# Later modulation chunks in column strips of 128 over the whole contraction

## Chip, cores and metric

The kernel runs on one core of a Trainium2 chip. The metric is the device time of one execution in microseconds, the median of several. TensorE multiplies and turns, VectorE, ScalarE and GpSimd (POOL) compute, and SyncE (SP) issues most DMAs; the engines have queues of their own and meet only at semaphores.

## What is computed

One step of a streaming encoder layer for 1024 prompt frames and 64 sample frames, model width 1024. The part that matters is the modulation, a vector-by-matrix product for each of the two conditioning vectors:

```python
def adaln_modulation(c, w, b):
    m = jnp.einsum('bd,de->be', jax.nn.silu(c), w) + b
    shift, scale, gate = jnp.split(m, 3, axis=-1)

# per layer
shift, scale, gate = adaln_modulation(c, w_ada_mix, b_ada_mix)      # 1024 x 3072
h = LN0(x) * (1 + scale) + shift
mix = retention and stick-breaking attention of h @ w_in            # 1024 x 3584
x = LN(alpha * x + gate * mix @ w_out)
shift, scale, gate = adaln_modulation(c, w_ada_ffn, b_ada_ffn)      # 1024 x 3072
x = LN(alpha * x + gate * hierarchical_moe(LN0(x) * (1 + scale) + shift))
```

## The kernel before

The two modulation products have 6144 columns together and are computed in twelve chunks of 512. The first four (shift and scale of the mixer) are needed at once and are done at the start; the change doesn't touch them. The other eight, i = 0 to 7 (chunk j = 4 + i), are spread among the input projections and written as rows to `mod_rows` in DRAM, from where a much later stage reads them back.

The input projection has seven groups of 512 columns of `w_in` (g = 0 to 6). A group is nine tokens' tiles of up to 128 rows, and a tile is 24 matmuls of 128x512 (eight slices of the contraction, each as high x high, high x low and low x high). A step k is one tile. All engines walk the same list `events`, which fixes their order: in front of a projection the splitting of the next tile of x and of the next weights into high and low parts, then `proj`, then the `turn` (four transposes of rotated queries or keys), then the modulation's events. `ada_at` puts the products of chunk i at the end of step 1, 2, 4, 6, 8, 10, 12 and 14. ("adasum", i) follows one step later, ("adaout", i) two steps later.

The parts of one chunk:

- SyncE, `load_ada` (L708 to L719): the 2 MB of weights into one of two buffers, when its former chunk is done, and one DMA of the 512 bias values to two partitions, when the row buffer is free.
- TensorE, "ada" (L1057 to L1069): eight matmuls of the 128x32 operand `silu_wide` (the two conditioning vectors in columns 0 and 1, zeros behind) with 128x512 weights. Slice c of the contraction goes to the column strip `32 * (c % 4)` of the array and so to 32 PSUM partitions of bank 5. Each strip ends with the sum over two of the eight slices.
- ScalarE, "ada" (L1487): copies the bank to `ada_acc` in SBUF.
- TensorE, "adasum" (L1051): one matmul with `row_of_tile`, 128x2, adds up the four strips, into bank 6 or 4.
- VectorE, "adaout" (L1851): adds the bias (and 1 for the scale's chunks) to the two rows of 512, into `row_out`.
- ScalarE, "adaout" (L1481): issues the DMA of the two rows to `mod_rows`.

An fp32 matmul is recorded as two passes, so eight matmuls are x16 in the profile. L876 is the line of the helper `mm`, L990 the turn, L1817 and L1824 the rope on VectorE, L1397 the copy of a turned tile, L1478 and L1849 the splitting of weights.

Of the kernel before, what the change touches and what calls it, by code (L numbers as in the profile page):

```python
# [15 lines left out]
ALU = mybir.AluOpType  # L16
# [7 lines left out]
P = 128  # L24
# [107 lines left out]
def stream_step(nc, a):  # L132
# [5 lines left out]
    with ExitStack() as ctx:  # L138
# [128 lines left out]
        last_before_kh = 5  # L267
        ada_rows = view(r_sq + C_END - C_MAIN, 2048)
        silu_wide = view(r_sq + C_END - C_MAIN + 2048, KC, 32)
        bias_row = view(r_sq + C_END - C_MAIN, 2, 512)  # L270
        row_out = view(r_sq + C_END - C_MAIN + 1024, 2, 512)
        ada_acc = view(r_b + 17408, 512)
        win, win_low = [[t[:, 4096 * i:4096 * i + 4096].rearrange("p (k n) -> p k n", k=KC) for i in range(2)]
                        for t in (projected_f["win"], projected_s["win_low"])]
        win_high = [projected_s[n][:].rearrange("p (k n) -> p k n", k=KC) for n in ["win_high"] * 6 + ["win_high_6"]]
# [50 lines left out]
        s_adap, s_adae, s_adat, s_mod = [sem(n) for n in  # L326
            ("first_ada_ready", "first_ada_copied", "first_ada_turned", "modulation_ready")]
        s_bias = [sem(f"bias_row_in{i}") for i in range(2)]
        s_acc, s_rsum, s_rowo = sem("ada_products"), sem("ada_summed"), sem("mod_row_ready")
        s_modw = [sem(f"mod_row_out{i}") for i in range(2)]  # L330
        s_sq = sem("sb_squares")
        s_lt, s_leA, s_leD = sem("x_turned"), sem("hT_by_act"), sem("hT_by_dve")
# [135 lines left out]
        for k, (g, t, ch) in enumerate(steps):  # L468
            if k == STEPS_BEFORE[4]:
                for i in range(ret_i, 36 + 1):  # L470
                    events.append(("ret", i))
                ret_i = 37
            if k + 1 in STEPS_BEFORE[1:7]:
                for c in range(KC):
                    split_event("w", g + 1, c)
            if g == 0 and t + 1 < TILES:
                split_event("x", t + 1, None)
            if k == STEPS_BEFORE[4]:
                events.append(("retfin",))
            if k == 0:  # L480
                events += [("h_turn", 1), ("h_turn", 2)]
            events.append(("proj", k))
            if g in (0, 5):
                lag.append((k, g, t))
            while lag and (k - lag[0][0] >= 2):
                _, g2, t2 = lag.pop(0)
                events.append(("turn", turn_no, g2, t2))
                turn_no += 1
            for name, later in (("adaout", 2), ("adasum", 1), ("ada", 0)):
                if k - later in ada_at:  # L490
                    events.append((name, ada_at[k - later]))
            if 0 <= k - STEPS_BEFORE[5] - 2 < TILES:
                events.append(("ret_turn", k - STEPS_BEFORE[5] - 2))
            if STEPS_BEFORE[2] + 2 <= k < STEPS_BEFORE[4]:
                for _ in range(2):
                    if ret_i <= 36:
                        if ret_i < 36 and ret_i % 4 == 0:
                            events.append(("turn", turn_no, 1, ret_i // 4))
                            turn_no += 1
                        events.append(("ret", ret_i))  # L500
                        if k + 1 < STEPS_BEFORE[4]:
                            ret_within.setdefault(k + 1, []).append(ret_i)
                        ret_i += 1
# [184 lines left out]
        def _(sp):  # L688
# [19 lines left out]
            def load_ada(j):  # L708
                if j < 6:
                    sp.wait_ge(s_adap, 4)  # L710
                else:
                    sp.wait_ge(s_adaq, max(n for n in range(j - 4) if ada_of[n] == ada_of[j - 4]) + 1)
                sp.dma_start(ada_m[ada_of[j - 4]], ada_src(j)).then_inc(s_adaM[ada_of[j - 4]], 16)
                if j < 6:
                    sp.wait_ge(s_adat, 4)
                else:
                    sp.wait_ge(s_rowo, j - 5)
                b = (b_ada_mix if j < 6 else b_ada_ffn)[0:1, (j % 6) * 512:(j % 6 + 1) * 512]
                sp.dma_start(bias_row[0:2, j % 2], b.to_broadcast([2, 512])).then_inc(s_bias[j % 2], 16)  # L719

            load_win(0)
            sp.dma_start(rot, consts[:, C_MAIN:C_END]).then_inc(s_rot, 16)
# [52 lines left out]

            sp.wait_ge(s_pv, NG - 4)
            for i in range(2):
                sp.wait_ge(s_modw[i], 16 * 4)
            sp.wait_ge(s_vo, 16 * TILES)

            def mod_row(ada, s, part):
# [90 lines left out]
        def _(pe):  # L872
# [166 lines left out]
            for ev in events:  # L1039
# [5 lines left out]
                elif ev[0] == "proj" and ev[1] > 0:  # L1045
                    proj(ev[1])
                elif ev[0] == "turn":
                    turn(*ev[1:])
                elif ev[0] == "ret_turn":
                    ret_turn(ev[1])  # L1050
                elif ev[0] == "adasum":  # L1051
                    i = ev[1]
                    pe.wait_ge(s_acc, i + 1)
                    if i >= 2:
                        pe.wait_ge(s_rowo, i - 1)
                    mm(bank(6 - 2 * (i % 2))[0:2, :], row_of_tile, ada_acc, start=True, stop=True).then_inc(s_rsum, 1)
                elif ev[0] == "ada":  # L1057
                    i = ev[1]
                    j = 4 + i
                    pe.wait_ge(s_adaM[ada_of[i]], 16 * ada_nth[i])  # L1060
                    if i >= 1:
                        pe.wait_ge(s_acc, i)
                    else:
                        pe.wait_ge(s_leA, 12)
                        pe.wait_ge(s_leD, 12)
                    for c in range(KC):
                        q = 32 * (c % 4)
                        last = mm(bank(5)[q:q + 32, :], silu_wide[:, c, :], ada_m[ada_of[i]][:, c, :], start=(c < 4), stop=(c >= 4))
                    last.then_inc(s_adaq, 1)  # L1069
                elif ev[0] == "ret" and not any(ev[1] in inside for inside in ret_within.values()):  # L1070
                    ret(ev[1])
# [291 lines left out]
        def _(act):  # L1363
# [35 lines left out]
            for ev in events:  # L1399
                if ev[0] == "h_turn":  # L1400
                    h_modulated(ev[1])
                elif ev[0] == "proj":
# [25 lines left out]
                    elif g == 3:  # L1428
                        c0, cw = Q_CHUNKS[ch]
                        if (t, ch) == (0, 0):  # L1430
                            act.wait_ge(s_rowo, 8)
                            for m in s_modw:
                                act.wait_ge(m, 64)
                        A(sqT[:, t, c0:c0 + cw], b[:, 0:cw], ACT.Copy).then_inc(s_freeA, 1)
                    elif g == 4:
                        act.wait_ge(s_proj, k + 1)
# [44 lines left out]
                elif ev[0] == "adaout":  # L1481
                    i = ev[1]
                    j = 4 + i
                    act.wait_ge(s_rowo, i + 1)
                    act.dma_start(mod_rows[j // 6, 0:2, (j % 6) * 512:(j % 6 + 1) * 512],
                                  row_out[0:2, i % 2]).then_inc(s_modw[i % 2], 16)
                elif ev[0] == "ada":  # L1487
                    i = ev[1]
                    act.wait_ge(s_adaq, i + 1)
                    if i >= 1:  # L1490
                        act.wait_ge(s_rsum, i)
                    A(ada_acc, bank(5), ACT.Copy).then_inc(s_acc, 1)
                elif ev[0] == "ret":
                    i = ev[1]
                    if i < 36:
# [201 lines left out]
        def _(dve):  # L1697
# [95 lines left out]
            for ev in events:  # L1793
# [57 lines left out]
                elif ev[0] == "adaout":  # L1851
                    i = ev[1]
                    j = 4 + i
                    dve.wait_ge(s_rsum, i + 1)
                    dve.wait_ge(s_bias[j % 2], 16 * (i // 2 + 1))
                    if i >= 2:
                        dve.wait_ge(s_modw[i % 2], 16 * (i // 2))
                    done(STT(row_out[0:2, i % 2], bank(6 - 2 * (i % 2))[0:2, :], 1.0 if j in (8, 9) else 0.0,
                             bias_row[0:2, j % 2], ALU.add, ALU.add), s_rowo, i + 1)
                elif ev[0] == "ret":  # L1860
                    if ev[1] < 36:
                        ret(ev[1])
# [499 lines left out]
```

## Time and profile before

| | us |
|---|---|
| median of 3 runs | 1352.38 (1347.73 to 1352.79) |
| the profiled execution | 1350.93 |
| its span in the profile | 1348.9 |
| TensorE busy | 1278.0 |
| VectorE busy | 745.0 |
| ScalarE busy | 557.8 |
| GpSimd busy | 275.9 |

The time of an execution is some 2 us longer than the span from its first to its last recorded instruction. Busy shares are means over the whole span. A matmul's recorded duration is longer than the time until the next one starts, since matmuls are pipelined; what one costs is read from start to start.

### The profile page before, as it was taken

The page shows a single profiled execution, that of the slowest core. Times are in us where ns is not written, and L with a number is a line of the kernel's source. Part 1 is how long each engine was busy: PE and PEld are TensorE (multiplying, and loading weights), DVE is VectorE, ACT ScalarE, POOL GpSimd, SP SyncE. Part 2 cuts the span into 40 slices and gives each one's busy share as a digit, 9 for nine tenths or more (in the row PEclk, how much of TensorE's full clock was granted, in tenths as well). Part 3 has the DMA queues.
Part 4 walks back from the last instruction along what each step waited for, and adds up shares of the span by engine and source line. Part 5 has one row for each costly group of instructions (what it writes and reads, how often), then busy time and mean ns, then how long its engine had stood idle before and what let it go on. Part 6 is the DMA issues. An engine that isn't in the chain of part 4 may idle for free.

```text
span 1348.9 us, 20046 instructions
## 1 busy us (share of the span) xinstructions
PE 1278.0 (95%) x7289; PEld 993.5 (74%) x7290; DVE 745.0 (55%) x1032; ACT 557.8 (41%) x791; POOL 275.9 (20%) x431
## 2 busy tenths in 40 slices
PE   4899999899999989999999979999999999999984
PEld 2666678898888856666688768888888888888851
DVE  5734232324422066667678874558897242458648
ACT  0432022333213155566534353447775332457522
POOL 0123320001200056666422120000000000000053
PEclk9999999899999999999999999999999999999997
DMA  9953320102031162121433469669999251649774
GB/s 332 336 187 124 129 71 1 63 1 79 0 102 36 48 199 64 33 63 33 159 117 125 168 232 367 233 247 357 398 399 384 83 212 62 249 165 396 287 249 163
DMA packets 138920, 234.55 MB, mean 174 GB/s; under 512 B 57472, under 2 KB 59080, under 8 KB 138856
## 3 DMA queue, kind: packets, MB, share of 16 engines
q1 hardware_dynamic: 128584, 196.42, 40.9%
q0 software_dynamic: 6496, 23.60, 5.1%
q10 hardware_dynamic: 3776, 13.67, 2.5%
q8 instruction: 42, 0.69, 0.2%
q14 instruction: 22, 0.18, 0.0%
HBM read 197.98 MB, written 35.68 MB: 173 GB/s over the span
## 4 chain that ended last, share of the span: by engine, by line
PE 66%; DVE 6%; POOL 4%; issue 3%; DMA 2%; ACT 1%; DVEq 0%; SPq 0%; POOLq 0%; ACTq 0%
PE psum L876 60%; POOL arena L2252 3%; PE psum L1110 2%; PE psum L1319 2%; DMA raw_even<-in_w_e_down 1%; PE psum L1325 1%; DVE arena L2191 1%; DVE arena L2190 1%; DVE arena L2183 1%; DVE arena L2182 1%; PE psum L990 0%; DMA arena<-expert_rows,smalls 0%; DMA h_rows<-arena 0%; DVE low_even L2132 0%; PE psum L1213 0%
## 5 line engine op out<-in xcount | busy, mean ns | idle before, releaser
L876 PE MATMUL psum<-arena 128*64 128x128 f32 (+10 forms) x1540 | 170.9, 360 | 24.9 <-DMA arena<-in_w_ada_mix 16.1
L876 PE MATMUL psum<-win_high,x_high 128*128 128x512 f32 x416 | 166.3, 400 | 1.8 <-DVE win_low L1849 1.8
L876 PE MATMUL psum<-high,h_high 128*128 128x512 f32 x416 | 162.5, 391 | 4.2 <-DVE h_low L2137 4.2
L876 PE MATMUL psum<-high,h_low 128*128 128x512 f32 x416 | 162.6, 391 | 0.0
L876 PE MATMUL psum<-win_low,x_high 128*128 128x512 f32 (+1 forms) x416 | 161.6, 391 | 0.0
L876 PEld LDWEIGHTS psum<-arena 128*64 128x64 f32 (+4 forms) x1540 | 86.2, 140 | 101.7 <-issue 70.6
L876 PE MATMUL psum<-win_high,x_low 128*128 128x512 f32 x384 | 149.8, 390 | 0.0
L2132 DVE TENSOR_TENSOR low_odd<-raw_odd,high 128x2048 fp32r<-128x2048 f32 x48 | 107.9, 2287 | 37.4 <-ACT high L1625 37.2
L2132 DVE TENSOR_TENSOR low_even<-raw_even,high 128x2048 fp32r<-128x2048 f32 x48 | 107.9, 2287 | 37.0 <-ACT high L1625 36.7
L1959 DVE TENSOR_TENSOR_SCAN arena<-arena,psum 128x512 f32<-128x512 f32 (+3 forms) x112 | 108.4, 1004 | 18.7 <-ACT arena L1569 18.6
L876 PEld LDWEIGHTS psum<-win_high,x_high 128*128 128x128 f32 x416 | 78.1, 188 | 33.3 <-issue 10.7
L2252 POOL TENSOR_TENSOR arena<-arena 128x512 f32<-128x512 f32 (+4 forms) x116 | 96.8, 835 | 9.3
L876 PEld LDWEIGHTS psum<-high,h_high 128*128 128x128 f32 x416 | 78.5, 189 | 20.7 <-issue 4.4
L1625 ACT ACTIVATE high<-raw_even 128x2048 fp32r<-128x2048 f32 x48 | 89.4, 1910 | 7.4 <-ACT arena L1670 5.3
L1625 ACT ACTIVATE high<-raw_odd 128x2048 fp32r<-128x2048 f32 x48 | 89.2, 1911 | 6.1 <-ACT arena L1670 6.1
L876 PEld LDWEIGHTS psum<-high,h_low 128*128 128x128 f32 x416 | 78.5, 189 | 16.3
L2298 POOL COPY smalls<-smalls 128x1 int32 x26 | 6.8, 261 | 405.6 <-PE psum L1319 399.9
L876 PEld LDWEIGHTS psum<-win_low,x_high 128*128 128x128 f32 (+1 forms) x416 | 75.6, 182 | 15.3
L876 PE MATMUL psum<-high,a_high 128*128 128x512 f32 x208 | 83.5, 402 | 2.4
L876 PEld LDWEIGHTS psum<-win_high,x_low 128*128 128x128 f32 x384 | 72.1, 188 | 15.5
L876 PE MATMUL psum<-low_even,h_high 128*128 128x512 f32 x208 | 81.6, 392 | 0.0
L876 PE MATMUL psum<-low_odd,h_high 128*128 128x512 f32 x208 | 80.9, 389 | 0.0
(287 smaller groups left out, 2282.1 us busy)
## 6 DMA issues: line engine op xcount, KB each, us to landing
raw_even<-in_w_e_gate SPq DMA_DIRECT2D x8, 2048.0 KB, 11.0
raw_even<-in_w_e_up SPq DMA_DIRECT2D x8, 2048.0 KB, 17.0
raw_even<-in_w_e_down SPq DMA_DIRECT2D x8, 2048.0 KB, 15.8
raw_odd<-in_w_e_gate SPq DMA_DIRECT2D x8, 2048.0 KB, 10.5
raw_odd<-in_w_e_up SPq DMA_DIRECT2D x8, 2048.0 KB, 16.9
raw_odd<-in_w_e_down SPq DMA_DIRECT2D x8, 2048.0 KB, 16.1
win<-in_w_in SPq DMA_DIRECT2D x7, 2048.0 KB, 8.0
expert_rows<-arena ACTq DMA_DIRECT2D x26, 512.0 KB, 6.2
```

Of the source, the lines that this page charges most:

```text
L876: pe_last[0] = nc.tensor.matmul(*x, **y)
L1110: last = nc.tensor.transpose(turned_weights(s)[0:r, a_, j * P:(j + 1) * P], weight[:, s % 3, a_, j * P:j * P + r], ident)
L1319: last = nc.tensor.transpose(psum[1][:, c // 4, (c % 4) * P:(c % 4 + 1) * P], hg[:, c * P:(c + 1) * P], ident)
L1325: last = nc.tensor.transpose(bank(at)[:, (f - f0) * P:(f - f0 + 1) * P], an[:, f * P:(f + 1) * P], ident)
L1625: A(chunk(high_w, c), chunk(raw_w[k], c), ACT.Copy).then_inc(s_wH, 1)
L1959: V.tensor_tensor_scan(out, out, floor, init, ALU.mult, ALU.max).then_inc(s_scan, 1)
L2132: TT(chunk(low_w[k], c), chunk(raw_w[k], c), chunk(high_w, c).bitcast(F32), ALU.subtract).then_inc(s_wL, 1)
L2182: done(TT(x, psum[2 * (t % 2)][0:r].rearrange("p a c -> p (a c)"), rows8[0:r, int(t == LAST)], ALU.mult), s_gated, t + 1)
L2183: done(STT(x, x1c[t][0:r], ALPHA, x, ALU.mult, ALU.add, accum_out=fin_nm[0:r, t:t + 1]), s_cacc, t + 1)
L2190: done(STT(x, x, fin_nm[0:r, v:v + 1], rows8[0:r, 2], ALU.add, ALU.mult), s_cg, v + 1)
L2191: STT(x, x, ln_rstd[0:r, v:v + 1], rows8[0:r, 3], ALU.mult, ALU.add).then_inc(s_cy, 1)
L2252: G.tensor_tensor(weight[:, s % 3, a_, 0:w], p[:, lo + 1:513], p[:, lo:512], ALU.subtract).then_inc(s_wm, 1)
```

## The change

Each of the four column strips now takes 128 of the chunk's 512 columns and runs over all eight slices of the contraction. So a chunk has 32 matmuls of 128 columns, with `silu_wide` loaded for each, and bank 5 holds the finished sums: the rows of strip q in its partitions 32 q and 32 q + 1. The summing matmul, ScalarE's copy, `ada_acc` and two semaphores go. VectorE's add reads bank 5 directly, as 128 partitions x 128 columns, and stands one step earlier, in front of the next projection. The bias arrives as four DMAs, each with 128 values to 32 partitions, and two DMAs, one per conditioning vector, write a chunk's rows. The next chunk's products wait for the add.

```diff
--- before.py
+++ after.py
@@ -267,9 +267,8 @@
         last_before_kh = 5
         ada_rows = view(r_sq + C_END - C_MAIN, 2048)
         silu_wide = view(r_sq + C_END - C_MAIN + 2048, KC, 32)
-        bias_row = view(r_sq + C_END - C_MAIN, 2, 512)
-        row_out = view(r_sq + C_END - C_MAIN + 1024, 2, 512)
-        ada_acc = view(r_b + 17408, 512)
+        bias_row = view(r_sq + C_END - C_MAIN, 2, 128)
+        row_out = view(r_sq + C_END - C_MAIN + 1024, 2, 128)
         win, win_low = [[t[:, 4096 * i:4096 * i + 4096].rearrange("p (k n) -> p k n", k=KC) for i in range(2)]
                         for t in (projected_f["win"], projected_s["win_low"])]
         win_high = [projected_s[n][:].rearrange("p (k n) -> p k n", k=KC) for n in ["win_high"] * 6 + ["win_high_6"]]
@@ -326,7 +325,7 @@
         s_adap, s_adae, s_adat, s_mod = [sem(n) for n in
             ("first_ada_ready", "first_ada_copied", "first_ada_turned", "modulation_ready")]
         s_bias = [sem(f"bias_row_in{i}") for i in range(2)]
-        s_acc, s_rsum, s_rowo = sem("ada_products"), sem("ada_summed"), sem("mod_row_ready")
+        s_rowo = sem("mod_row_ready")
         s_modw = [sem(f"mod_row_out{i}") for i in range(2)]
         s_sq = sem("sb_squares")
         s_lt, s_leA, s_leD = sem("x_turned"), sem("hT_by_act"), sem("hT_by_dve")
@@ -479,6 +478,8 @@
                 events.append(("retfin",))
             if k == 0:
                 events += [("h_turn", 1), ("h_turn", 2)]
+            if k - 1 in ada_at:
+                events.append(("adaout", ada_at[k - 1]))
             events.append(("proj", k))
             if g in (0, 5):
                 lag.append((k, g, t))
@@ -486,7 +487,7 @@
                 _, g2, t2 = lag.pop(0)
                 events.append(("turn", turn_no, g2, t2))
                 turn_no += 1
-            for name, later in (("adaout", 2), ("adasum", 1), ("ada", 0)):
+            for name, later in (("ada", 0),):
                 if k - later in ada_at:
                     events.append((name, ada_at[k - later]))
             if 0 <= k - STEPS_BEFORE[5] - 2 < TILES:
@@ -715,8 +716,9 @@
                     sp.wait_ge(s_adat, 4)
                 else:
                     sp.wait_ge(s_rowo, j - 5)
-                b = (b_ada_mix if j < 6 else b_ada_ffn)[0:1, (j % 6) * 512:(j % 6 + 1) * 512]
-                sp.dma_start(bias_row[0:2, j % 2], b.to_broadcast([2, 512])).then_inc(s_bias[j % 2], 16)
+                for q in range(4):
+                    b = (b_ada_mix if j < 6 else b_ada_ffn)[0:1, (j % 6) * 512 + q * P:(j % 6) * 512 + (q + 1) * P]
+                    sp.dma_start(bias_row[32 * q:32 * q + 32, j % 2], b.to_broadcast([32, P])).then_inc(s_bias[j % 2], 16)
 
             load_win(0)
             sp.dma_start(rot, consts[:, C_MAIN:C_END]).then_inc(s_rot, 16)
@@ -775,7 +777,7 @@
 
             sp.wait_ge(s_pv, NG - 4)
             for i in range(2):
-                sp.wait_ge(s_modw[i], 16 * 4)
+                sp.wait_ge(s_modw[i], 32 * 4)
             sp.wait_ge(s_vo, 16 * TILES)
 
             def mod_row(ada, s, part):
@@ -1048,24 +1050,19 @@
                     turn(*ev[1:])
                 elif ev[0] == "ret_turn":
                     ret_turn(ev[1])
-                elif ev[0] == "adasum":
-                    i = ev[1]
-                    pe.wait_ge(s_acc, i + 1)
-                    if i >= 2:
-                        pe.wait_ge(s_rowo, i - 1)
-                    mm(bank(6 - 2 * (i % 2))[0:2, :], row_of_tile, ada_acc, start=True, stop=True).then_inc(s_rsum, 1)
                 elif ev[0] == "ada":
                     i = ev[1]
                     j = 4 + i
                     pe.wait_ge(s_adaM[ada_of[i]], 16 * ada_nth[i])
                     if i >= 1:
-                        pe.wait_ge(s_acc, i)
+                        pe.wait_ge(s_rowo, i)
                     else:
                         pe.wait_ge(s_leA, 12)
                         pe.wait_ge(s_leD, 12)
                     for c in range(KC):
-                        q = 32 * (c % 4)
-                        last = mm(bank(5)[q:q + 32, :], silu_wide[:, c, :], ada_m[ada_of[i]][:, c, :], start=(c < 4), stop=(c >= 4))
+                        for q in range(4):
+                            last = mm(bank(5)[32 * q:32 * q + 32, 0:P], silu_wide[:, c, :],
+                                      ada_m[ada_of[i]][:, c, q * P:(q + 1) * P], start=(c == 0), stop=(c == KC - 1))
                     last.then_inc(s_adaq, 1)
                 elif ev[0] == "ret" and not any(ev[1] in inside for inside in ret_within.values()):
                     ret(ev[1])
@@ -1430,7 +1427,7 @@
                         if (t, ch) == (0, 0):
                             act.wait_ge(s_rowo, 8)
                             for m in s_modw:
-                                act.wait_ge(m, 64)
+                                act.wait_ge(m, 128)
                         A(sqT[:, t, c0:c0 + cw], b[:, 0:cw], ACT.Copy).then_inc(s_freeA, 1)
                     elif g == 4:
                         act.wait_ge(s_proj, k + 1)
@@ -1482,14 +1479,10 @@
                     i = ev[1]
                     j = 4 + i
                     act.wait_ge(s_rowo, i + 1)
-                    act.dma_start(mod_rows[j // 6, 0:2, (j % 6) * 512:(j % 6 + 1) * 512],
-                                  row_out[0:2, i % 2]).then_inc(s_modw[i % 2], 16)
-                elif ev[0] == "ada":
-                    i = ev[1]
-                    act.wait_ge(s_adaq, i + 1)
-                    if i >= 1:
-                        act.wait_ge(s_rsum, i)
-                    A(ada_acc, bank(5), ACT.Copy).then_inc(s_acc, 1)
+                    cols = slice((j % 6) * 512, (j % 6 + 1) * 512)
+                    for q in range(2):
+                        act.dma_start(mod_rows[j // 6, q, cols].rearrange("(q n) -> q n", q=4),
+                                      row_out[q:P:32, i % 2]).then_inc(s_modw[i % 2], 16)
                 elif ev[0] == "ret":
                     i = ev[1]
                     if i < 36:
@@ -1851,12 +1844,12 @@
                 elif ev[0] == "adaout":
                     i = ev[1]
                     j = 4 + i
-                    dve.wait_ge(s_rsum, i + 1)
-                    dve.wait_ge(s_bias[j % 2], 16 * (i // 2 + 1))
+                    dve.wait_ge(s_adaq, i + 1)
+                    dve.wait_ge(s_bias[j % 2], 64 * (i // 2 + 1))
                     if i >= 2:
-                        dve.wait_ge(s_modw[i % 2], 16 * (i // 2))
-                    done(STT(row_out[0:2, i % 2], bank(6 - 2 * (i % 2))[0:2, :], 1.0 if j in (8, 9) else 0.0,
-                             bias_row[0:2, j % 2], ALU.add, ALU.add), s_rowo, i + 1)
+                        dve.wait_ge(s_modw[i % 2], 32 * (i // 2))
+                    done(STT(row_out[:, i % 2], bank(5)[:, 0:P], 1.0 if j in (8, 9) else 0.0,
+                             bias_row[:, j % 2], ALU.add, ALU.add), s_rowo, i + 1)
                 elif ev[0] == "ret":
                     if ev[1] < 36:
                         ret(ev[1])
```

## Rows read from the trace of the kernel before

**Rows 1.** The page: the span, TensorE's busy time, the chain that ended last.
```profile
span 1348.9 us, 20046 instructions
...
PE 1278.0 (95%) x7289; PEld 993.5 (74%) x7290; DVE 745.0 (55%) x1032; ACT 557.8 (41%) x791; POOL 275.9 (20%) x431
...
PE 66%; DVE 6%; POOL 4%; issue 3%; DMA 2%; ACT 1%; DVEq 0%; SPq 0%; POOLq 0%; ACTq 0%
```

**Rows 2.** VectorE's add by its line: count, least/median/longest ns, first and last start.
```profile
L1858 DVE SCALAR_TENSOR_TENSOR arena<-psum,arena x8: 678/679/680, 86.0 to 179.4; 2x512 f32<-2x512 f32 x8
```

**Rows 3.** Stretches: length, busy us (instructions) of PE, PEld, DVE, ACT, POOL; clock; DMA; GB/s.
```profile
157.00:181.00 24.00, 24.00 (x108) 16.32 (x108) 6.51 (x10) 1.13 (x2) 8.36 (x8) 1.00 0.08 28
241.00:247.00 6.00, 1.86 (x12) 1.31 (x10) 5.22 (x9) 4.52 (x9) 0.00 (x0) 0.86 0.77 267
```

**Rows 4.** Waits in us, times, longest: TensorE's from 60 to 310, VectorE's from 66 to 182.
```profile
PE psum L876 <- ACT smalls L1397: 4.2, 1, 4.2
PE psum L876 <- DVE win_low L1849: 1.1, 1, 1.1
...
DVE smalls L1817 <- PE psum L876: 56.1, 14, 5.9
```

**Rows 5.** Timeline of TensorE (start, us): a turn, the summing product of chunk 1, a projection.
```profile
84.40 0.60 PE L990 MATMUL psum<-smalls 128*128 128x128 f32 x4
84.94 1.02 PE L876 MATMUL psum<-arena,smalls 128*2 128x512 f32 x2
85.89 0.50 PE L876 MATMUL psum<-win_high,x_high 128*128 128x512 f32 x1
86.22 0.40 PE L876 MATMUL psum<-win_low,x_high 128*128 128x512 f32 x1
```

**Rows 6.** Timeline of TensorE: a turn followed directly by a projection.
```profile
199.08 0.60 PE L990 MATMUL psum<-smalls,arena 128*128 128x128 f32 x4
...
199.75 0.39 PE L876 MATMUL psum<-win_low,x_high 128*128 128x512 f32 x1
```

**Rows 7.** Timeline of TensorE around the summing product between two projections, chunk 5.
```profile
142.07 0.39 PE L876 MATMUL psum<-win_high,x_high 128*128 128x512 f32 x1
...
142.52 0.39 PE L876 MATMUL psum<-win_high,x_low 128*128 128x512 f32 x1
...
144.13 0.40 PE L876 MATMUL psum<-win_low,x_high 128*128 128x512 f32 x1
```

**Rows 8.** Timeline of TensorE: sum of chunk 0 with products of chunk 1, then a projection.
```profile
76.16 0.59 PE L876 MATMUL psum<-arena,smalls 128*2 128x512 f32 x1
...
78.82 0.50 PE L876 MATMUL psum<-win_high,x_high 128*128 128x512 f32 x1
```

**Rows 9.** Timeline: products of chunk 2 with their weight loads, then a projection.
```profile
92.00 1.92 PE L876 MATMUL psum<-arena 128*32 128x512 f32 x16
...
92.45 0.13 PEld L876 LDWEIGHTS psum<-arena 128*32 128x32 f32 x4 [0.30 <-issue]
92.88 0.13 PEld L876 LDWEIGHTS psum<-arena 128*32 128x32 f32 x4 [0.30 <-issue]
...
93.85 0.50 PE L876 MATMUL psum<-win_high,x_high 128*128 128x512 f32 x1
```

**Rows 10.** Timeline of weight loads of short matmuls in the attention stage.
```profile
518.81 0.55 PEld L876 LDWEIGHTS psum<-arena 128*64 128x64 f32 x16
519.27 0.55 PEld L876 LDWEIGHTS psum<-smalls 128*64 128x64 f32 x16
519.84 0.14 PEld L1110 LDWEIGHTS psum<-smalls,arena 128*128 128x128 f32 x1
```

**Rows 11.** Timeline of SyncE's issues: the bias DMAs of chunks 0 and 1.
```profile
44.53 3.80 SPq L719 DMA_DIRECT2D arena<-in_b_ada_mix  x1
...
49.50 4.75 SPq L719 DMA_DIRECT2D arena<-in_b_ada_mix  x1
```

**Rows 12.** DMA issues from 66 to 181: count, KB each, median us from issue to landing.
```profile
arena<-in_w_ada_ffn SPq DMA_DIRECT2D x6, 2048.0 KB, 8.0
```

## Prediction

> **What bounds the kernel now.** I read the page first. TensorE is busy for 1278.0 of 1348.9 us and its matmuls are 66% of the chain that ended last [rows 1]. That share is a mean over many stages, so the second view is the table of stretches. The eight later modulation chunks lie among the first two projection groups; their last row is added at 179.4 us [rows 2]. In the stretch 157 to 181 us TensorE is busy for all 24.00 us, at the full clock (1.00, that is 2.4 GHz), with the DMA engines at 0.08; VectorE has 6.51 us of work and ScalarE 1.13 [rows 3]. Third, the waits: between 60 and 310 us TensorE waits for another engine three times, and the two rows shown are the large ones (4.2 and 1.1 us); both lie after 181 us. In the chunk stretch it is the other way round, VectorE's rope waits 56.1 us in total for TensorE [rows 4]. So in this stretch TensorE's own instructions set the time: what it no longer does there moves everything behind it forward, unless something else turns out to be late.
>
> **What the removed summing product costs.** Its matmul is recorded as two passes; the profile shows it in eight places, and what surrounds it decides the price, since the array also pays for changing between full width and a narrow strip.
>
> After a turn (chunks 1 to 4): from the first transpose to the second projection matmul it is 86.22 - 84.40 = 1.82 us with the summing product between [rows 5], and 199.75 - 199.08 = 0.67 us where a turn is followed directly by a projection [rows 6]. The difference is 1.15 us. The product itself, from 84.94 to 85.89, is 0.95 of it; the other 0.20 are the two changes of width.
>
> Between two projections (chunks 5 to 7): from the last matmul of one to the second of the next it is 144.13 - 142.52 = 1.61 us. Without a product this would be two ordinary steps, 142.52 - 142.07 = 0.45 us for two. The difference is 1.16 us [rows 7].
>
> Chunk 0: the summing product overlaps with the products of chunk 1, since they use other strips. The two together take 78.82 - 76.16 = 2.66 us [rows 8]; the products alone take 1.85 us (below), so 0.81 us is saved.
>
> Together 4 x 1.15 + 3 x 1.16 + 0.81 = 8.9 us that leave TensorE.
>
> **What the new products cost.** Today a chunk has 8 matmuls of 512 columns, recorded as 16 passes. Four start at once, one per strip of 32 array columns, and the next four 92.88 - 92.45 = 0.43 us later; from the first to the next projection it is 93.85 - 92.00 = 1.85 us, which is 4 x 0.43 + 0.13 us for the change of width [rows 9]. The new chunk has 32 matmuls of 128 columns, 64 passes, or 16 rounds of four. The columns streamed per strip stay the same: 4 x 512 before and 16 x 128 now. If a round costs a quarter of 0.43, the chunk takes 16 x 0.11 + 0.13 = 1.85 us, no change; that is the lower bound, as the streaming itself doesn't shrink.
>
> What grows is the number of instructions: 64 weight loads and 64 matmul passes instead of 16 and 16. No row shows narrow 128-column matmuls of this kind. The nearest is in the attention stage: 16 weight loads, each followed by a short matmul on one of two strips of 64 columns, advance from 518.81 to 519.27, 29 ns a pair, and the next 16 from 519.27 to 519.84, 36 ns with a change of form at the end [rows 10]. At 29 ns a pair a round of four takes 0.115 us and the chunk 16 x 0.115 + 0.13 = 1.97 us. These loads carry 64 columns and ours only 32, so this should be near the upper bound for a smooth flow. I take 1.90 us, between the two: +0.05 us a chunk, +0.4 us over eight.
>
> The Trainium skill ("TensorEngine Tiling (Array Packing)", Performance Considerations) says that every matmul has an overhead of about 60 cycles and warns against taking a tiling factor from a dimension that is already small. That speaks against cutting 512 columns into 128. By my estimate from that page (60 cycles at 2.4 GHz, 25 ns, for 48 more passes, nothing overlapping), it would add 1.2 us a chunk and turn the sum to about +1 us; the short pairs of this trace, at 29 ns in all, say instead that the overhead hides behind the other strips' work as long as four strips share a round.
>
> **What moves on the other engines.** ScalarE's copy of the partial sums (line 1492) goes and one more DMA issue per chunk comes; ScalarE is nearly idle here [rows 3]. VectorE's add shrinks from 2x512 to 128x128. It took 0.68 us on 512 elements a partition [rows 2], and has 128 now, so it is not longer. It moves to right after the products, ahead of the next projection. There VectorE waits for the products to end, the bias rows and the row store of two chunks before. Behind it in its queue is only the rope of the projection that TensorE has just begun, 24 steps of 0.23 us or 5.5 us later, so a wait of some 3 us there is free. The next chunk's products wait for this add, since they use the same PSUM bank; the chunks lie at least one projection apart. Cost: nothing; uncovered, it would be the lateness beyond that cover.
>
> SyncE issues four bias DMAs for one. In the quiet part this is some 1 us more per chunk on a queue with long gaps. In the full part it may matter: the first two bias issues held the queue for 3.80 and 4.75 us, while earlier loads drained [rows 11]. If all four were held like that, the weights of chunk 1 would be issued 3 x 3.80 = 11.4 us later, at about 60 us instead of 48.3. A load of this size lands 8.0 us after its issue on a quiet queue [rows 12], so at 68 us, and TensorE uses it at 76.16 [rows 8]. The cover is 8 us and I cost this at nothing; below nothing too, since no load is waited for in the stretch. For the last chunk the distance between issue and use shrinks by a summing product, about 1 us; none of the waits of [rows 4] is on such a load.
>
> **The sum.** -8.9 + 0.4 = -8.5 us. It is made against the profiled execution, 1350.9 us (span 1348.9 and 2.0 around it): 1342.4 us. The three timed runs have 1352.4 as median but 1351.0 as mean, so the profiled one is typical and I don't shift it. Bounds of this case alone: rounds at 0.11 give 8.9 us gained, at 0.115 7.9; with some us of run-to-run spread, 1341 to 1344.
>
> **Rivals.**
> *The flow of short instructions doesn't hold (slower).* The rows show 32 short pairs in a line; a chunk has 64. If the issue side falls behind once what stood queued is used up, four strips no longer start together and each further pass costs a whole 0.11 us. With 36 pairs at 29 ns and 28 at 0.11 us the chunk takes 1.0 + 3.1 + 0.13 = 4.2 us, +2.4 us over today, +19 us over eight, against 8.9 saved: 1361 us. It decides from 1.85 + 1.1 = 2.95 us a chunk on, 44 ns a pair. For it: nothing here shows a longer run at 29 ns. Against it: the pace didn't fade within the 32 pairs, and TensorE's queue can fill during the long matmuls before. Chance 0.11. The Trainium skill ("TensorE: Matmul & The Clock Gate", the section on 56 ns against 53.3 ns) knows such a limit, 62 ns per matmul when the sequencer decodes in software. As an estimate from that page 64 x 62 ns = 4.0 us a chunk, and about 1359 us. The pairs at 29 ns in this trace are twice as fast as that, at least over 32 of them.
> *The flow holds only partly.* At 36 ns a pair, the slower of the two groups, a chunk takes 64 x 0.036 + 0.13 = 2.4 us and 4.6 us of the gain are lost: 1346.5 us. Chance 0.12.
> *The gain is given back.* TensorE waits 4.2 us for ScalarE's turned copy at 241 to 247 us [rows 3, 4]. If what feeds that place, or the new early wait on VectorE, were late in absolute time, part or all of 8.5 us would be lost: 1343 to 1351 us. Against it: the loads behind that place are issued on TensorE's progress and the DMA engines are at 0.08 before. Chance 0.17.
> *The forecast*, 1341 to 1344 us: chance 0.60.
>
> **How the numbers follow.** The likeliest gives 1342.4. Leaving out the slow rival (0.11) and a few in a hundred on either side, the range is 1340 to 1350.5. About 0.5%, 6.8 us, is what a measurement of this kernel can tell from no change. The forecast is 1.7 us beyond that, so some of its 0.60 falls short of it by measurement alone: faster 0.56. The rest of it, most of the partial flow and of the gain given back make same 0.33. Slower 0.11.
>
> **What the changed profile would show.** The 128*2 form gone; the products as 64 passes of 128*32 128x128 a chunk; from their first pass to the next projection 1.85 to 1.97 us (above 2.95 the change loses); turns followed by a projection in 0.67 us; TensorE still busy throughout the chunk stretch; the wait of 4.2 us as long as now and some 8.5 us earlier. It would be wrong if that wait is longer than before by the gain, if TensorE shows waits on the bias or modulation loads, or if the first products of chunk 1 start after 76.2.

## The result

The changed kernel takes 1341.49 us (median of 5 runs, 1340.4 to 1343.6), the kernel before 1349.24 us in the runs beside it. The ratio is 0.9931, with a 95% interval from 0.9912 to 0.9949: faster by 0.7%, between 7 and 12 us; the two medians lie 7.75 us apart. The forecast was 1342.4 us and 8.5 us of gain, counted from 1350.9 us.

The profiled execution of the changed kernel took 1340.75 us. From its page:

```profile
span 1338.9 us, 20793 instructions
...
PE 1272.6 (95%) x7657; PEld 1003.9 (75%) x7658; DVE 747.7 (56%) x1032; ACT 552.8 (41%) x783; POOL 279.7 (21%) x431
...
PE 69%; DVE 5%; POOL 4%; issue 3%; ACT 1%; DMA 1%; POOLq 0%; ACTq 0%; DVEq 0%
```

The span is 10.0 us shorter than that of [rows 1], though TensorE got 368 more matmul passes and is busy for only 5.4 us less. (Busy time counts overlapping strips once, so it says little about such a change.) What the chunks cost is read from start to start. First a chunk's products behind a turn, on the timeline, against [rows 9]:

```profile
88.63 0.60 PE L992 MATMUL psum<-smalls 128*128 128x128 f32 x4
...
89.16 1.69 PEld L878 LDWEIGHTS psum<-arena 128*32 128x32 f32 x64 [0.17 <-issue]
89.16 1.95 PE L878 MATMUL psum<-arena 128*32 128x128 f32 x64
...
91.05 0.50 PE L878 MATMUL psum<-win_high,x_high 128*128 128x512 f32 x1
```

From the first pass to the next projection it is 1.89 us, where the old products took 1.85. 64 passes fit into the time of 16. And where the summing product stood, a turn is followed by a projection, against [rows 5]:

```profile
82.70 0.60 PE L992 MATMUL psum<-smalls 128*128 128x128 f32 x4
83.06 0.48 PE L878 MATMUL psum<-win_high,x_high 128*128 128x512 f32 x1
83.37 0.40 PE L878 MATMUL psum<-win_low,x_high 128*128 128x512 f32 x1
```

0.67 us, as in [rows 6], for 1.82. TensorE still sets the time there: a stretch between 140 and 168 us, and TensorE's waits from 60 to 310, against [rows 3, 4]:

```profile
140.00:168.00 28.00, 28.00 (x234) 22.93 (x233) 5.74 (x10) 0.00 (x0) 10.13 (x9) 1.00 0.23 79
```

```profile
PE psum L878 <- ACT smalls L1394: 4.2, 1, 4.2
...
PE psum L878 <- DVE win_low L1842: 0.4, 1, 0.4
```

The wait of 4.2 us is as long as before. The one for the split weights of the third group is 0.4 us for 1.1, which the forecast didn't have.

To compare runs I use a **stretch** with clear ends: from the first projection matmul to the matmul that ends the wait of 4.2 us. All eight chunks lie in it. Its ends in the kernel before, and then in the changed one (timelines of TensorE):

```profile
51.45 0.47 PE L876 MATMUL psum<-win_high,x_first_high 128*128 128x512 f32 x1 [0.81 <-DVE x_low L1847]
...
247.04 0.80 PE L876 MATMUL psum<-arena,smalls 128*128 128x128 f32 x2 [4.19 <-ACT smalls L1397]
```

```profile
50.56 0.47 PE L878 MATMUL psum<-win_high,x_first_high 128*128 128x512 f32 x1 [0.81 <-DVE x_low L1840]
...
236.71 0.80 PE L878 MATMUL psum<-arena,smalls 128*128 128x128 f32 x2 [4.20 <-ACT smalls L1394]
```

The stretch was 195.59 us and is 186.15 us: 9.44 us less. Another 0.89 us was there before its start, and 0.3 us went again behind it, which gives the 10.0 us of the span. The 0.89 is no part of the change. It is there already at TensorE's products that wait for the last modulation weights of the start, 40.80 us before and 39.91 us after, ahead of the first changed instruction (a bias DMA at 44.53 and 45.69 us). In three executions of the changed kernel the stretch begins between 50.56 and 53.35 us, in the twelve profiled executions of this document between 49.8 and 54.8 us.

Behind the stretch the lead isn't kept evenly. At the start of attention the clock granted to TensorE drops to its lower level (1.2 GHz) for a while in both kernels, and for longer in the changed one; in both, TensorE had stood idle for 1.7 us shortly before. Clock is the figure behind POOL's count, a mean over the stretch. The same place in the kernel before, in the changed one, and in another execution of the changed one ("changed again, 2" below):

```profile
477.50:482.50 5.00, 4.93 (x18) 1.80 (x18) 3.63 (x7) 2.60 (x5) 3.74 (x12) 0.67 0.97 217
```

```profile
467.30:472.50 5.20, 4.74 (x14) 1.69 (x14) 3.61 (x6) 2.49 (x4) 4.02 (x12) 0.53 0.80 179
```

```profile
470.10:475.30 5.20, 4.66 (x28) 2.36 (x28) 4.55 (x6) 3.83 (x6) 4.12 (x12) 1.00 0.72 161
```

The third is the same kernel as the second, had the same idle time (1.73 us), and has the full clock there, so the lower level isn't brought by the change. When the same instructions of the first two traces are set side by side, the lead is 10.2 us at 252 us of the old trace, 8.4 to 9.0 us behind this place, and 10.4 us again at 812 us, where the experts begin and TensorE again has less than the full clock. Such parts come and go between executions: from the end of the stretch to the end of the program the changed kernel took 1102.2, 1102.6 and 1099.8 us in three executions, the kernel before 1101.9. With the start, which moves by 2.8 us, they are the greater part of the scatter of the times.

### The profile page after: what moved, and what is told of

The parts are those of the page before. It is cut to its first block, busy times and chain, and to the rows that moved or that the text cites. A ratio compares the mean times of both kernels' runs of the same rounds, so it can differ in the third digit from the quotient of the medians.

```text
span 1338.9 us, 20793 instructions
## 1 busy us (share of the span) xinstructions
PE 1272.6 (95%) x7657; PEld 1003.9 (75%) x7658; DVE 747.7 (56%) x1032; ACT 552.8 (41%) x783; POOL 279.7 (21%) x431
## 4 chain that ended last, share of the span: by engine, by line
PE 69%; DVE 5%; POOL 4%; issue 3%; ACT 1%; DMA 1%; POOLq 0%; ACTq 0%; DVEq 0%
PE psum L878 63%; POOL arena L2245 3%; PE psum L1107 2%; PE psum L1316 2%; PE psum L1322 1%; DVE arena L2184 1%; DVE arena L2183 1%; DVE arena L2176 1%; PE psum L1210 1%; DVE arena L2175 1%; PE psum L992 0%; DMA arena<-expert_rows,smalls 0%; PE psum L1004 0%; PE psum L1115 0%; POOL arena L2239 0%
## 5 line engine op out<-in xcount | busy, mean ns | idle before, releaser
L878 PEld LDWEIGHTS psum<-arena 128*64 128x64 f32 (+5 forms) x1924 | 96.6, 134 | 95.8 <-issue 66.5
## 6 DMA issues: line engine op xcount, KB each, us to landing
raw_odd<-in_w_e_gate SPq DMA_DIRECT2D x8, 2048.0 KB, 10.4
```

The lines of the kernel that those rows point to most:

```text
L878: pe_last[0] = nc.tensor.matmul(*x, **y)
```

## Experiments

The stretch resolves what the time of a whole execution can't. This table has it for each run; its ends are rows like the ones above.

| kernel | start | end | stretch | to the changed kernel | one chunk's products | ratio to before (95%) |
|---|---|---|---|---|---|---|
| before | 51.45 | 247.04 | 195.59 | +9.44 | 1.85 | |
| changed | 50.56 | 236.71 | 186.15 | | 1.88 | 0.9931 (0.9912 to 0.9949) |
| changed again, 1 | 51.23 | 237.42 | 186.19 | +0.04 | 1.88 | 0.9920 (0.9903 to 0.9937) |
| changed again, 2 | 53.35 | 239.53 | 186.18 | +0.03 | 1.88 | 0.9955 (0.9938 to 0.9972) |
| sum kept | 54.31 | 249.33 | 195.02 | +8.87 | 1.88 | 1.0010 (0.9994 to 1.0027) |
| before without sum | 53.42 | 239.44 | 186.02 | -0.13 | 1.85 | 0.9789, other work later |
| strip outermost | 53.04 | 271.19 | 218.15 | +32.00 | 5.88 | 1.0162 (1.0140 to 1.0185) |
| two slices a strip | 53.28 | 240.12 | 186.84 | +0.69 | 1.95 | single run |
| half the columns | 51.62 | 238.09 | 186.47 | +0.32 | 1.92 | 0.9928 (0.9912 to 0.9944) |
| bias twice | 51.86 | 237.97 | 186.11 | -0.04 | 1.88 | 0.9938 (0.9924 to 0.9953) |
| last add late | 54.76 | 241.52 | 186.76 | +0.61 | 1.88 | single run |
| chunks in pairs | 49.83 | 235.10 | 185.27 | -0.88 | 3.63 for two | 0.9927 (0.9913 to 0.9941) |

### The changed kernel again

> The changed kernel once more, for its interval and for what differs in the start. Theory: the gain is TensorE's time in the chunk stretch, 8.6 us in the first comparison of the traces, so the ratio lies between 0.991 and 0.996. The first trace showed 10.0 us of span: 0.9 of it already there before the first changed instruction, 0.5 at the split of the third group's weights, the rest traded back and forth later. If that 0.9 us belongs to the change, it comes back here; if it is spread between executions, it doesn't need to.

> The changed kernel beside the two above on one chip, so that they can be compared with it: 0.991 to 0.995 of the kernel before.

Measured: 1340.9 and 1343.9 us, ratios 0.9920 and 0.9955. The stretch agrees within 0.04 us over the three executions, its start moves by 2.8 us. So a difference of 0.1 us in the stretch means something, a start that is 0.9 us earlier doesn't. The three ratios give gains of 0.45, 0.7 and 0.8%; the lowest lies below the 0.5% that the prediction took as the least one can tell from no change.

### The summing product put back

```diff
-            for name, later in (("ada", 0),):
+            for name, later in (("adasum", 1), ("ada", 0)):
...
+                elif ev[0] == "adasum":
+                    pe.wait_ge(s_rot, 16)
+                    mm(bank(6 - 2 * (ev[1] % 2))[0:2, :], row_of_tile, rot[:, 0:512], start=True, stop=True)
```

> The changed kernel with one 128x2 by 128x512 matmul per chunk put back where the summing product stood; nothing reads its result. Theory: the array's time for this product with its two changes of width is the whole gain, so 8.9 us come back (7 x 1.15 and 0.8 to 1.15 for the first, which overlapped with other strips before and can do so again): ratio to the kernel before 0.999 to 1.001. Rival: the gain comes from what went with it (ScalarE's copy, the earlier add, the shorter handshake): then this kernel stays at 0.993 to 0.995.

Measured: 1352.37 us, ratio 1.0010 (0.9994 to 1.0027), and the stretch is 8.87 us longer, with 8.9 forecast. Its timeline shows the old rhythm again:

```profile
87.27 0.60 PE L992 MATMUL psum<-smalls 128*128 128x128 f32 x4
87.81 1.02 PE L878 MATMUL psum<-arena,smalls 128*2 128x512 f32 x2
88.76 0.50 PE L878 MATMUL psum<-win_high,x_high 128*128 128x512 f32 x1
```

One matmul per chunk, whose result nobody reads, takes all but 0.57 us of the gain in the stretch away. The rival, that ScalarE's copy or the shorter handshake brought it, falls as the cause of the main part. The 0.57 us are what two of the experiments below are about (the next one and "The last add late again").

### The kernel before without its summing product

```diff
-            for name, later in (("adaout", 2), ("adasum", 1), ("ada", 0)):
+            for name, later in (("adaout", 1), ("ada", 0)):
...
-                    dve.wait_ge(s_rsum, i + 1)
+                    dve.wait_ge(s_acc, i + 1)
...
-                    done(STT(row_out[0:2, i % 2], bank(6 - 2 * (i % 2))[0:2, :], ...
+                    done(STT(row_out[0:2, i % 2], ada_acc[0:2, :], ...
```

> The kernel before, products of 512 columns and ScalarE's copy kept, but without the summing product: VectorE adds the bias to the copied sums of strip 0 alone, one step earlier, so the rows leave out the other three strips. Theory: it gains 8.9 us on the kernel before, ratio 0.9934, and its chunk takes 1.85 us for 1.88 of the changed one, so it is 0.2 us faster than the changed kernel, which can't be told apart by time. Rival: the removed copy has a share in the gain; then it gains less than the changed kernel by that share.

Measured: the modulation rows differ, so everything behind them works on other numbers (presumably tokens go to other experts), and the time of the whole (1325.24 us, ratio 0.9789) says nothing on the change. I hadn't thought of that when I wrote the expectation. The stretch lies ahead of the experts and can be read: 186.02 us, 0.13 us less than the changed kernel's. Against the kernel before it is 9.57 us shorter: this kernel lacks the summing product and has the last add one step earlier, as the changed one. Copy and wide products are both still there, so neither has a share that could be seen; the 0.13 us is about what eight chunks of 1.85 us save over eight of 1.88 (0.24).

### The loops exchanged: strip by strip

```diff
-                    for c in range(KC):
-                        for q in range(4):
+                    for q in range(4):
+                        for c in range(KC):
```

> The changed kernel with its two loops exchanged: all eight slices of strip 0 first, then strip 1, and so on; the same 32 matmuls. Theory: four strips share a round only because neighbours in the queue lie on different strips. Then 64 passes follow one another at 0.11 us, 7.0 to 7.2 us a chunk for 1.88, 42 us more in all, about 1383 us. If TensorE can start instructions out of order as far ahead as 16 passes, it would be 1.9 to 3 us a chunk and 1341 to 1350 us.

Measured: 1373.44 us, ratio 1.0162 (1.0140 to 1.0185). A chunk:

```profile
99.68 5.95 PE L878 MATMUL psum<-arena 128*32 128x128 f32 x64
...
105.56 0.50 PE L878 MATMUL psum<-win_high,x_high 128*128 128x512 f32 x1
```

5.88 us for 1.88, and 8 x 4.00 = 32.0 us are just what the stretch grew by. The order of the loops is worth more than three times the whole change. The direction was as the theory said; the size was not: 7.0 to 7.2 us a chunk and 1383 us were expected. Four strips strictly in turn would take 7.1 us, so at each change of strip some 0.4 us overlap. The single starts in the trace show it: passes follow one another 0.109 us apart, and the next strip's first pass starts with the thirteenth of the sixteen.

### Two slices on a strip before the next

```diff
-                    for c in range(KC):
+                    for c0 in range(0, KC, 2):
                         for q in range(4):
+                            for c in (c0, c0 + 1):
```

> The changed kernel with two slices of the contraction on one strip before the next strip's turn: four passes in a row on each strip, for two. In the exchanged loops of the third experiment TensorE began the next strip some 3 to 4 passes before the former was done. If it looks about 4 passes ahead, at most two strips overlap here and a chunk takes 2.7 to 3.7 us for 1.88; if it looks ahead much farther, as the four strips started together suggest, it stays at 1.9 to 2.2 us.

Measured: 1.95 us a chunk (start to start, from 92.09 to 94.04 us), hardly more than 1.88, and the stretch grew by 0.69 us. So "it looks about 4 passes ahead" is wrong as I had put it. The first four passes of a chunk start within 0.04 us, and passes of one strip were 0.109 us apart above; so all four strips start at once, though the fourth strip's first pass is the thirteenth in the queue. Both results fit if passes go in order to their strip and each strip can hold about four that wait: four in a row then don't block the way to the next strip, sixteen do until twelve of them have started. That would give 0.4 us of overlap at each change of strip, as seen. The four waiting places are inferred from these two runs; no row shows them.

### Half the columns per matmul

```diff
-                    for c in range(KC):
-                        for q in range(4):
-                            last = mm(bank(5)[32 * q:32 * q + 32, 0:P], ...
+                    for n0 in (0, 64):
+                        for c in range(KC):
+                            for q in range(4):
+                                last = mm(bank(5)[32 * q:32 * q + 32, n0:n0 + 64], ...
```

> The changed kernel with the 128 columns of a strip done as two halves of 64, one after the other, each over all eight slices: 64 matmuls and 128 passes a chunk, the same columns streamed. It asks how near the new form is to the limit of instructions. If the flow of pairs is bounded at about 29 ns, as in the attention stage, a chunk takes 128 x 0.029 + 0.13 = 3.8 us for 1.88, +1.96 us, +15.7 us in all, 1357 us: slower than the kernel before. If streaming still bounds it, a chunk stays at 1.9 us and the time at 1341 us. Loads of 32 columns might go faster than those of 64 (16 ns a pair): then also 2.0 to 2.2 us.

Measured: 1340.92 us, ratio 0.9928 (0.9912 to 0.9944), no different from the changed kernel. A chunk:

```profile
90.33 1.99 PE L878 MATMUL psum<-arena 128*32 128x64 f32 x128
...
92.25 0.50 PE L878 MATMUL psum<-win_high,x_high 128*128 128x512 f32 x1
```

128 passes in 1.92 us, 15 ns each with their weight loads, 0.04 us a chunk more. The bound of 29 ns a pair, on which the upper end of the forecast and a rival rested, isn't there for loads of 32 columns on four strips. The new form has at least twice the room it needs: twice the instructions cost 0.04 us a chunk, so it is streaming that bounds it, not their number.

### The bias DMAs doubled

```diff
-                for q in range(4):
+                for q, row in [(q, row) for q in range(4) for row in (bias_row, bias_spare)]:
...
-                    sp.dma_start(bias_row[32 * q:32 * q + 32, j % 2], ...
+                    sp.dma_start(row[32 * q:32 * q + 32, j % 2], ...
```

> The changed kernel with each of its four bias DMAs a chunk issued a second time, to a spare place. Theory: SyncE's queue is covered, at the full start too, so the time stays within 0.2% of the changed kernel, 1340 to 1343 us, though the weights of chunk 1 are issued some 5 us later. Rival: the bias DMAs cost something at the full queue, and the doubled ones show TensorE waiting for the weights of chunk 1 at 75 us, by 1 to 5 us.

Measured: 1342.29 us, ratio 0.9938 (0.9924 to 0.9953), stretch 186.11 us, and no wait for a modulation load in it. SyncE's issues in the changed kernel, against [rows 11], and then with the bias doubled:

```profile
45.69 6.47 SPq L721 DMA_DIRECT2D arena<-in_b_ada_mix  x4
52.21 0.42 SPq L714 DMA_DIRECT2D arena<-in_w_ada_mix  x1
```

```profile
45.49 8.33 SPq L722 DMA_DIRECT2D arena<-in_b_ada_mix  x8
53.87 0.42 SPq L715 DMA_DIRECT2D arena<-in_w_ada_mix  x1
```

Four bias issues hold the full queue for 6.47 us and eight for 8.33; one held it for 3.80. How long the hold is depends on when it begins (2.3 and 3.8 us for one, 5.2 to 6.7 for four, over the executions of this document); its end is steadier. The weights of chunk 1 go out behind it at 48.4 to 48.9 us with one bias issue, at 51.4 to 52.2 with four and at 53.9 with eight. I read the hold as a wait for room in the queue, which the later ones pass soon after the first; no row shows the room itself. The doubled issues delay these weights by 1.7 us, not by the 5 of the expectation. They are used at 75.2 and 76.5 us, and the 1.3 us between these two are the difference in the start of the stretch.

### The last add late again

```diff
-            if k - 1 in ada_at:
+            if k - 1 in ada_at and ada_at[k - 1] < 7:
...
+            if k == 16:
+                events.append(("adaout", 7))
```

> The changed kernel with the last chunk's add and its row DMAs moved back to where they stood, after the projection of step 16. Theory: in the kernel before, this add and the DMA issue behind it stand in front of the split of the third group's weights on VectorE and ScalarE, and so cost the first projection of that group 0.7 us of TensorE time (a wait of 1.1 us for win_low where the changed kernel has 0.4). Then the wait is 1.1 us again and the time from the first projection to the wait of 4.2 us grows from 181.6 to 182.3 us. Rival: the 0.7 us come from the removed copy or the removed product; then the wait stays at 0.4 us.

Measured: the stretch is 0.61 us longer than the changed kernel's, and the wait is back:

```profile
PE psum L880 <- DVE win_low L1844: 1.1, 1, 1.1
```

The mechanism can be read on ScalarE. In the kernel before, the DMA of the last row stands in its queue ahead of the split of the third group's weights, and waits for VectorE's add, which stands behind the rope. The split starts 2.36 us behind the start of the last rope (180.47 - 178.11). In the changed kernel the last add is done long before, and it is 0.32 us (168.75 - 168.43): 2.0 us earlier. VectorE and ScalarE in the kernel before, then in the changed one:

```profile
178.11 0.69 DVE L1817 TENSOR_TENSOR smalls<-psum,arena 128x512 f32<-128x512 f32 x1 [4.99 <-PE psum L876]
...
179.43 0.68 DVE L1858 SCALAR_TENSOR_TENSOR arena<-psum,arena 2x512 f32<-2x512 f32 x1
...
180.14 0.23 ACTq L1485 DMA_DIRECT2D mod_rows<-arena  x1
180.47 2.19 ACT L1478 ACTIVATE win_high<-win 128x512 fp32r<-128x512 f32 x4 [13.57 <-PE psum L876]
```

```profile
168.43 0.69 DVE L1810 TENSOR_TENSOR smalls<-psum,arena 128x512 f32<-128x512 f32 x1 [4.18 <-PE psum L878]
...
168.75 4.28 ACT L1475 ACTIVATE win_high<-win 128x512 fp32r<-128x512 f32 x8 [39.12 <-PE psum L878]
```

The two traces divide the gain of the stretch in the same way. At this rope the lead is 9.68 us (178.11 - 168.43), of which 0.89 was there before the stretch: 8.79 us come from the chunks. The remaining 0.65 of the 9.44 us are gained between here and the end of the stretch, where this wait lies.

### Chunks in pairs

```diff
-        ada_at = {1: 0, 2: 1, 4: 2, 6: 3, 8: 4, 10: 5, 12: 6, 14: 7}
+        ada_at = {2: (0, 1), 5: (2, 3), 8: (4, 5), 11: (6,), 14: (7,)}
...
-                            last = mm(bank(5)[32 * q:32 * q + 32, 0:P], ...
+                            last = mm(bank(5 + i % 2)[32 * q:32 * q + 32, 0:P], ...
```

> The changed kernel with chunks 0 and 1, 2 and 3, 4 and 5 put side by side (after steps 2, 5 and 8), odd chunks in bank 6 instead of 5. Theory: each change between full width and strips costs some 0.15 us beside the streaming, and three chunks no longer pay two of them: 3 x 0.3 = 0.9 us less TensorE time between 60 and 170 us, 1340.6 us; by time alone hardly told apart from the changed kernel. If loads or rows come late for two chunks at once, TensorE waits instead for a modulation load at steps 5 or 8 and it is slower by what the wait shows.

Measured: 1340.22 us, ratio 0.9927 (0.9913 to 0.9941). Two chunks together:

```profile
94.05 3.70 PE L877 MATMUL psum<-arena 128*32 128x128 f32 x128
97.68 0.50 PE L877 MATMUL psum<-win_high,x_high 128*128 128x512 f32 x1
```

The stretch is 0.88 us shorter, with 0.9 forecast, and no load comes late. Three pairs save 0.29 us each, two changes of width. It is the shortest stretch of all, but 0.88 us can't be told apart by the time of the whole: beside this kernel's 1340.22 us the changed kernel had 1343.92, and on the two other occasions 1341.49 and 1340.9.

## Why the prediction came out as it did

- **The bound.** TensorE sets the time in the chunk stretch: right. With one product per chunk put back, 8.87 of the 9.44 us go.
- **The removed product, 8.9 us.** Right: 8.87 us came back with it. The working split the 1.15 us a chunk into 0.95 for the product and 0.20 for the two changes of width. That split was off, the sum was not: the two passes of the product start 0.43 us apart, as wide passes do in [rows 9], so streaming is 0.86 of it and the two changes are 0.29. The chunks in pairs show the same 0.29 by themselves.
- **The new products, +0.05 us a chunk, between 1.85 and 1.97.** 1.88 measured, +0.03 (0.24 us in all for 0.4). The lower bound, a quarter of 0.43 us a round, was nearly exact. The upper bound was mis-sized. It was taken from pairs of 29 ns on two strips of 64 columns; on four strips of 32, pairs go at 15 ns and perhaps less.
- **The add and the row DMA, "Cost: nothing".** This is the step that failed: a term that the sum put at nothing was 0.61 us, in favour of the change. I asked what is queued behind the add at its new place and not what had been queued behind it at its old one. For the last chunk this was the split of the next weights; in the kernel before, the last row's DMA stood in ScalarE's queue ahead of that split and TensorE waited 1.1 us for it, for 0.4 us in the changed kernel. Putting this add late again brought 0.61 us back. With this term the sum is -8.87 + 0.24 - 0.61 = -9.24 us, against 9.44 in the stretch. 0.2 us remain open, and so does their cause.
- **The bias issues at the full queue.** Right that they are covered; mis-sized in the pessimistic case, with 3.8 us of delay for the weights of chunk 1 (52.2 for 48.4; 3.0 to 3.8 over all executions) where 11.4 was the bound.
- **The rivals.** The flow of short instructions doesn't fail, in the 64 passes nor in 128; the slow rival and the partial flow together got 0.23, and half the columns per matmul leaves nothing of them; the 4.0 us a chunk of the slow rival's second estimate weren't seen either. The rule of the Trainium skill ("TensorEngine Tiling (Array Packing)", Performance Considerations), about 60 cycles of overhead for each matmul, which by my estimate would have turned the sum to +1 us, doesn't add up like this across strips: 48 more passes cost 0.03 us. The gain given back: nothing was given back in the stretch, and behind it the lead varies by 1 to 2 us, where the clock drops.

The mechanism of the main term was right, and the forecast gain, 8.5 us, 0.9 short of that in the stretch. That the forecast time came within 1 us of the median is in part luck: beside one another the medians differed by 7.75, 9.87 and 6.89 us on three occasions, and the changed kernel's own median lay anywhere between 1340.9 and 1343.9.

## What to carry to other kernels

Work that only mends a bad split of a reduction can cost more than it computes: it also pays for leaving the array's full width and coming back, here 0.29 us beside 0.86 us of streaming. When column strips are used, let neighbours in the queue lie on different strips; the same 32 matmuls took 1.88 or 5.88 us by the order of two loops. When an instruction moves, look at both places: what waits behind it where it goes, and what has waited behind it where it was.

## What the runs showed of the hardware

- On four strips of 32 array columns, fp32 passes that stream 64 columns each advance at 15 ns a pass including the weight load, over 128 passes in a row (1.92 us a chunk). The prediction's upper bound went by 29 ns.
- Four passes in a row on one strip cost almost nothing (1.95 us a chunk for 1.88), sixteen in a row cost 4.0 us (5.88 us a chunk). The overlap between strips ends somewhere between.
- A change from full width to strips and back costs about 0.3 us for both, whether one summing product (1.15 us for 0.86 of streaming) or chunks lie between (three pairs saved 0.88 us).
- On SyncE's full queue the first tiny DMA is held (3.80 us), and further ones add less each: 6.47 us for four, 8.33 for eight. The hold is shorter when it begins later; behind it the next load goes out at 48.4 to 48.9, 51.4 to 52.2 and 53.9 us.
